# Turns of the long convolution's first half placed at the end of attention

### What is the reference?

```python
def centred_long_conv(z, h):
    L = z.shape[1]
    n = 2 * L
    y = jnp.fft.irfft(jnp.fft.rfft(z, n=n, axis=1) * jnp.fft.rfft(h, n=n, axis=0)[None], n=n, axis=1)
    return y[:, L // 2: L // 2 + L]

def hyena_mixer(u, short_w, short_b, filt, bias):
    ...
    v, x1, x2 = jnp.split(uc, 3, axis=-1)
    h = hyena_filters(L, *filt)
    z = v
    for n, gate in enumerate((x1, x2)):
        z = gate * (centred_long_conv(z, h[n]) + bias[n] * z)
    return z

def even_mixer(...):
    ...
    att_l = attend_blocked(qn_l, qr_l, ...)
    hy_l = hyena_mixer(u_lat[..., :i_hy], short_w, short_b, filt, f_bias)
    y_lat = jnp.concatenate([hy_l, att_l], axis=-1) @ w_out
```

### What was edited?

The 16 transposes of the first half's first turn, and the four copies that take them out of the banks, are issued at the end of the attention block instead of the start of the long convolution's block. TensorE waits there until z has landed and the last slot of attention has been read. The second half and the whole second order stay where they were. The semaphores and tiles that both blocks use are made once, in the constructor; the instructions themselves are the same.

```diff
@@ class Kernel
+        self.zt_full, self.zt_read = self.sem("y_ztf"), self.sem("y_ztr")
+        self.hy_zt = [self.at(f"h_zt{h}", at, [P, M_LAT, D_HY // 2]) for h, at in enumerate((X0 + 7168, H0 + 18304))]
@@ attention, tensor
             row_sums(HEADS - 1)
+            e.wait_ge(k.hy_landed, 32)
+            e.wait_ge(slot_read, next_slot())
+            turn_rows(k, e, 0)
@@ attention, scalar
             slots(row, exps, row_sums, row, context)
+            copy_rows(k, e, 0, 0)
+
+
+def turn_rows(k, e, h):
+
+    CH = D_HY // 2
+    for m in range(M_LAT):
+        for c in range(2):
+            tr = e.transpose(k.bank[:, 4 * h + m // 2, m % 2 * CH + c * P:m % 2 * CH + (c + 1) * P],
+                             k.hy_z[:, 2 * h + c, m * P:(m + 1) * P], k.ident[:, :])
+        if m % 2:
+            tr.then_inc(k.zt_full, 1)
+
+
+def copy_rows(k, e, h, before):
+
+    for m in range(0, M_LAT, 2):
+        e.wait_ge(k.zt_full, before + m // 2 + 1)
+        e.activation(k.hy_zt[h][:, m:m + 2, :].rearrange("p m c -> p (m c)"), k.bank[:, 4 * h + m // 2, :],
+                     ACT.Copy).then_inc(k.zt_read, 1)
@@ hyena, tensor
             for order in range(2):
-                turn_lat(order, 0)
+                if order:
+                    turn_lat(order, 0)
                 turn_lat(order, 1)
@@ hyena, scalar
             for order in range(2):
                 for h in range(2):
-                    for m in range(0, M_LAT, 2):
-                        e.wait_ge(zt_full, order * TURNS + 4 * h + m // 2 + 1)
-                        e.activation(zt[h][:, m:m + 2, :].rearrange("p m c -> p (m c)"), k.bank[:, 4 * h + m // 2, :],
-                                     ACT.Copy).then_inc(zt_read, 1)
+                    if order or h:
+                        copy_rows(k, e, h, order * TURNS + 4 * h)
```

More of the change, by code:

```diff
@@ L1629, in hyena @@
     ys = [k.at(f"h_ys{h}", ys_at[h], [P, 14, CH]) for h in range(2)]
-    zt = [k.at(f"h_zt{h}", zt_at[h], [P, M_LAT, CH]) for h in range(2)]
+    zt = k.hy_zt
     cv = [k.at(f"h_cv{h}", zt_at[h], [P, 2, LAT]) for h in range(2)]
@@ L1638, in hyena @@
     landed, spec_in, gate_in = k.hy_landed, k.hy_spec_in, k.hy_gate_in
-    zt_full, zt_read, xh_ready, sp_full, sp_read = (k.sem("y_" + n) for n in ("ztf", "ztr", "xh", "spf", "spr"))
+    zt_full, zt_read = k.zt_full, k.zt_read
+    xh_ready, sp_full, sp_read = (k.sem("y_" + n) for n in ("xh", "spf", "spr"))
     ti_landed, ys_done = k.sem("y_ti"), k.sem("y_ys")
@@ L1687, in turn_lat @@
                     e.wait_ge(yr_read, (order - 1) * SUMS + (8 if h else 5))
[L1688 to L1693, removed]
+                turn_rows(k, e, h)
             def turn_ctx(order, h):
```

### What does the profiler show before the change?

How to read it: one execution, slowest core, us unless ns; L and a number is a source line. 1 busy time by engine, 2 the same in 40 slices (tenths; PEclk the granted TensorE clock), 3 DMA queues, 4 the chain that set the end, 5 groups by cost and what they waited for, 6 DMA issues and landing times. The chain is left out here.

```text
span 3319.4 us, 38011 instructions
## 1 busy us (share of the span) xinstructions
PE 3135.3 (94%) x14662; PEld 2503.3 (75%) x14662; DVE 1817.2 (55%) x2635; ACT 923.4 (28%) x1059; POOL 431.5 (13%) x411
## 2 busy tenths in 40 slices
PE   7999997999767999999999999999969999999999
PEld 6788854554666888888888887777758888888887
DVE  5767465675886444444444456677763433323333
ACT  4211144444112221111111111577762311111111
POOL 1100013776221100000000012000001000000000
PEclk7999997999888999999999999999979999999999
DMA  5454300003112112222222221211112111111111
GB/s 197 158 183 148 130 1 1 1 1 123 73 45 108 42 51 77 76 76 76 76 76 76 83 89 48 84 40 38 41 76 76 45 51 44 51 51 49 46 51 76
DMA packets 72185, 234.74 MB, mean 71 GB/s; under 512 B 9783, under 2 KB 19383, under 8 KB 70552
## 3 DMA queue, kind: packets, MB, share of 16 engines
q1 hardware_dynamic: 47352, 168.85, 14.6%
q0 software_dynamic: 14240, 50.94, 4.7%
q10 hardware_dynamic: 10496, 13.63, 1.2%
HBM read 207.70 MB, written 25.69 MB: 70 GB/s over the span
## 5 line engine op out<-in xcount | busy, mean ns | idle before, releaser
L253 PE MATMUL bank<-h_pair,w_hi 128*128 128x512 f32 (+1 forms) x2448 | 620.2, 380 | 24.5 <-DVE h_pair L2016 23.6
L253 PEld LDWEIGHTS bank<-h_pair,w_hi 128*128 128x128 f32 x2448 | 442.5, 188 | 113.6 <-issue 25.3
L239 DVE TENSOR_TENSOR w_lo<-w_raw,w_hi 128x1024 fp32r<-128x1024 f32 x194 | 263.9, 1360 | 340.3 <-ACT w_hi L233 337.6
L269 PE MATMUL bank<-h_pair,w_hi 128*128 128x512 f32 x1344 | 366.8, 394 | 0.0
L233 ACT ACTIVATE w_hi<-w_raw 128x1024 fp32r<-128x1024 f32 x194 | 203.9, 1051 | 569.5 <-PE bank L269 218.4
L253 PE MATMUL bank<-h_pair,w_lo 128*128 128x512 f32 (+1 forms) x1224 | 353.5, 379 | 0.0
L1947 DVE SCALAR_TENSOR_TENSOR x<-bank,c_mods,x 128x1024 f32<-128x1024 f32 (+3 forms) x280 | 273.9, 1007 | 145.0 <-PE bank L253 141.9
L269 PEld LDWEIGHTS bank<-h_pair,w_hi 128*128 128x128 f32 x1344 | 227.9, 188 | 43.4
L253 PEld LDWEIGHTS bank<-h_pair,w_lo 128*128 128x128 f32 x1224 | 221.3, 188 | 44.1
L269 PE MATMUL bank<-h_pair,w_lo 128*128 128x512 f32 x672 | 208.3, 391 | 0.0
L269 PE MATMUL bank<-hid_pair,w_hi 128*128 128x512 f32 x704 | 192.9, 395 | 0.0
(11 more groups left out here) (399 smaller groups left out, 5164.5 us busy)
## 6 DMA issues: line engine op xcount, KB each, us to landing
w_raw<-in_weights SPq DMA_DIRECT2D x194, 512.0 KB, 3.2
ada_rows<-in_ada_rows POOLq DMA_DIRECT2D x86, 256.0 KB, 3.8
ada_early<-in_ada_early SPq DMA_DIRECT2D x48, 256.0 KB, 3.1
c_rows<-in_ada_rows POOLq DMA_DIRECT2D x42, 256.0 KB, 3.8
x<-in_x SPq DMA_DIRECT2D x2, 5120.0 KB, 15.0
ada_w<-in_ada_w SPq DMA_DIRECT2D x16, 512.0 KB, 17.0
u_scratch<-uc POOLq DMA_DIRECT2D x12, 640.0 KB, 3.5
spec_lat<-f_spec ACTq DMA_DIRECT2D x4, 1792.0 KB, 7.0
```

The lines of the kernel that those rows point to most:

```text
L239: e.tensor_tensor(k.w_lo[s][:, :], k.w[s][:, :], k.w_hi[s][:, :].bitcast(F32), ALU.subtract).then_inc(k.split_lo[s], 1)
L253: mm = e.matmul(out[:, c:c + m], w[:, c1:c1 + P], x[:, c:c + m], start=(first and kk == 0 and n == 0), stop=(last and kk == kt - 1 and n = ...
L269: mm = e.matmul(out[:, c:c + m], w, x[:, half, c:c + m], start=(first and n == 0), stop=(last and n == 2))
```

### How long did it take before?

| | |
|---|---|
| time, median of 3 runs | 3319.68 us (3319.53 to 3321.07) |
| time of the profiled execution | 3321.2 us, span 3319.4 us |
| mean granted clock of TensorE | 0.971 |
| PE (TensorE) busy | 3135.3 us, 94% |
| DVE (VectorE) busy | 1817.2 us, 55% |
| ACT (ScalarE) busy | 923.4 us, 28% |
| POOL (GpSimd) busy | 431.5 us, 13% |

### What was predicted before the run?

VectorE was taken to set the pace where the change acts, idling 4.63 us before its butterfly. Taking 4.3 us off the path gave 3319.7 - 4.3 = 3315.4 us, with a range of 3312.8 to 3317.8.

### What happened to the run time?

The kernel needs nearly the same time, 0.25% less.

The changed kernel takes 3311.74 us (median of 12 runs, 3310.7 to 3314.92) against 3320.52 us of the kernel before (12 runs beside it, 3318.98 to 3325.33): ratio 0.9975, 95% interval 0.9967 to 0.9983. In a second comparison, on another occasion, it was 3312.97 against 3319.26 us, ratio 0.9982 (0.9973 to 0.9991); one slow run of the changed kernel, 3552.3 us at a granted clock of 0.841, is left out of that median, which is 3313.41 us with it. So the gain is 8.8 us in one comparison and 6.3 us in the other; forecast were 4.3 us. The two intervals overlap, so the difference between the comparisons is within the noise.

The account below looks back on a forecast made before the run.

Parts of the forecast that it names:

- VectorE ends attention, and the turns and copies fit under it: End of attention: turns and copies, 4.3 us from 823.36, end by 827.7, inside VectorE's remaining 6.0 us; its end at 829.36 stays.
- 4.3 us leave the path at the start of the long convolution: After the barrier: VectorE's butterfly can start at about 829.7 instead of 833.99, taking 4.3 us off the path.
- The second half's turns stay hidden: Start of the long convolution: the second half's turns run under the first butterfly, which lasts about 10 us.
- A side remark beside it: Second half's turns: they come without the 6.6 us pause of before, which changes nothing on the path.
- Everything behind follows VectorE's start, and the later stages shift with it: All stages behind the butterfly's start: they shift along with it, so 3319.7 - 4.3 = 3315.4 us.
- A transform that catches the clock at another moment may give or cost one or two microseconds: Long convolution, where VectorE waits 8 times, 13.2 us in total, for TensorE's transforms: one or two microseconds either way.
- the strongest rival of the forecast: Transforms after TensorE's burst, pause and burst run longer at low clock, costing over 4.3 us: 3322 us; no separate chance given.

### Why was the prediction wrong?

The forecast was 3315.4 us, with 3312.8 to 3317.8 as the range and the whole gain at 0.13%. The first comparison has 3311.74 us, ratio 0.9975 (0.9967 to 0.9983), 1.1 us below the range and beyond 0.2%. A second comparison of the same two kernels has 3312.97 us, ratio 0.9982 (0.9973 to 0.9991); this is just inside the range, and its interval takes in the forecast ratio of 0.9987. The direction was right, the gain too small: 4.3 us forecast, 8.8 and 6.3 measured, and 8.5 in both pairs of traces, counted from the end of attention.

- **VectorE ends attention, and the turns and copies fit under it: right.** They ran from 822.54 to 825.27 us, while VectorE worked until 828.40. They took 2.7 us where the forecast had 4.3, since the turns had a granted clock of 1.00 there and 0.50 in the kernel before; both fit.
- **4.3 us leave the path at the start of the long convolution: right.** The idle time of VectorE in front of its butterfly went from 4.63 to 0.32 us. With the four copies left behind the barrier the butterfly came 2.40 us behind the last scale, so about half of it is the copies' part. With 4.3 us of additions put in front of the butterfly the time was 3320.19 against 3319.51 us, ratio 1.0000 (0.9990 to 1.0009): no gain left.
- **The second half's turns stay hidden: right.** The first transform comes 10.39 us behind the butterfly's start in both kernels. A side remark beside it was not right: these turns were to come without the pause of before, given as 6.6 us where the trace has 6.97 us. They still came behind a pause of 4.24 us and took 3.65 us at a granted clock of 0.50; that cost nothing on the path.
- **"Everything behind follows VectorE's start, and the later stages shift with it": wrong, and this is the step that failed.** The sum put the change of all later stages at nothing. Behind VectorE's first product with the spectrum the changed kernel is another 4.2 us shorter in both pairs of traces, although its instructions there are the same: 1.1 us in the first order of the long convolution, 1.1 us up to the second layer's output product, 2.8 us at the start of it, less 0.8 us behind. In each of these pieces the granted clock of TensorE differs. In the long convolution it is 0.93 instead of 0.87 in the first 25 us behind that product. At the output product TensorE pauses for 2.68 us in both kernels, 1,600 us later; in the kernel before it comes out of the pause at a granted clock of 0.50 (1.2 GHz), the lower of its two levels, and in the changed one at 1.00 (2.4 GHz). Behind that the changed kernel loses 0.8 us, with a granted clock of 0.91 over 20 us where the kernel before has 1.00. With the pause filled by spare matmuls in both kernels, the stretch from the copy of the product's first operand to its first update of x took 23.59 us in the kernel before and 23.53 us in the changed one, instead of 24.38 and 21.54, and the gain behind attention was 6.3 instead of 8.5 us.
- **"A transform that catches the clock at another moment may give or cost one or two microseconds": the mechanism was right, its size and its place were not.** It was thought of for the long convolution only, where it measured 1.1 us in its first order. Summed over all that follows, the pieces with another clock came to 4.2 us.
- **The moved turns change TensorE's clock behind them, which the strongest rival of the forecast feared as a cost (3322 us): no.** With the turns left out and the early start kept, all from attention's last scale to the end took 2482.0 us, against 2481.5 and 2481.7 with them and 2490.0 and 2490.2 in the kernel before. What decides in these traces is when the long convolution starts. With the turns moved and the start put back by the 4.3 us of additions, the execution had the old clock in both places, 0.86 over the first 25 us and 0.50 behind a pause of 2.65 us, and took 2491.8 us. Of the seven executions profiled with a pause of about 2.7 us there, the three with the late start had 0.50 behind it, and the four that start 2.2 or 4.3 us earlier had 1.00.

The main cause of the measured outcome is thus the 4.3 us of VectorE's wait that the change takes off the path: the wait in front of the butterfly fell from 4.63 to 0.32 us. The other 4.2 us of the traces go with what this earlier start does to the places of the clock's low stretches. For the largest piece, 2.8 us, the run with the pause filled shows it; for the others the clock differs in the right place and direction, and no run took it away by itself.

Ahead of attention's end the low stretches differ between two executions of the same kernel: from 500 to 560 us the kernel before had a mean granted clock of 0.72 in one and 0.66 in the other. The Trainium skill, "TensorE: Matmul & The Clock Gate", section "What's actually happening", says that the monitor behind the clock runs freely, so that the same kernel has another number of slow matmuls from run to run. The traces agree with it there. Behind attention they don't bear it out, since two executions of each kernel had their parts within 0.2 us.

Three things stay open. The first is why the median gain was 8.8 us in one comparison and 6.3 us in another, as far as that is more than noise. The profiled executions of the first comparison, 3321.2 and 3311.67 us, lie near their medians; in the second comparison that of the kernel before, 3322.18 us, lies at the top of a spread that begins at 3316.99, and that of the changed kernel, 3311.43 us, near the bottom of one that begins at 3310.98. So the two pairs of traces are alike, but not every execution is like them, and how many have the low stretch at the pause is not known. The second is why a pause of the same length is followed by the low clock in one kernel and not in the other. A later start alone does not bring it about in every case: with the early start kept and the 4.3 us of additions put behind the long convolution, the clock did not fall at the output product, but there the pause was only 1.71 us. The third is the 1.1 us between the long convolution's first order and the second layer's output product: 0.6 us of it had arisen by 1040 us, where the granted clock is 0.76 instead of 0.74 over 26 us, and the rest was not taken apart.

### What carries over to other kernels?

Work of idle engines that stands behind a barrier and needs nothing of the engine that reaches the barrier last can be moved in front of it. The direct gain is the wait that it takes away on the other side, 4.3 us here, read off the two timelines. Where TensorE's granted clock steps between 0.5 and 1 in many places, as here, a shift of a few microseconds is not passed on unchanged: forecast the direct part from the rows, and widen the range by some microseconds on either side for the later pauses of TensorE, wherever in the program they stand (the one here was worth 2.8 us). When a gain is larger than its cause, cut both traces at landmarks and look for the pieces where equal work has another length, before looking for a reason near the change.

### What was not expected of the hardware?

A pause of TensorE of about 2.7 us, 1,600 us behind the change, was followed by a granted clock of 0.50 in the kernel before and of 1.00 in the changed one, in two executions of each, and the difference is worth 2.8 us. The 16 turns in front of the barrier ran at a granted clock of 1.00 and took 1.94 us; the 16 turns of the second half behind it ran at 0.50 after a pause of 4.24 us and took 3.65 us. Filling the pause of 2.68 us with spare matmuls kept the clock at 1.00 but won nothing, as the filling took 4.83 us.
